# Retrieval block on eight cores: all duplicate expert rows decided at one time, and the spread matrix built by token matmuls

**Profiler page.** One profiled execution on the slowest core, in us unless ns is written; L12 is line 12 of the kernel. 1 busy time (PEld: TensorE's weight loads), 2 busy tenths in 40 slices (PEclk: granted clock), 3 DMA queues, 4 the chain that ended last, 5 costly groups with the idle time before them and its releaser, 6 DMA issues.

```text
span 723.6 us, 6461 instructions; the slowest of 8 cores (716.4 to 723.6 us)
## 1 busy us (share of the span) xinstructions
PE 511.4 (71%) x2508; PEld 220.8 (31%) x2508; DVE 376.2 (52%) x752; ACT 85.0 (12%) x267; POOL 209.6 (29%) x135
## 2 busy tenths in 40 slices
PE   3799999998767677587943036323395878999984
PEld 0122332343212222156623034122241334444321
DVE  0400299321100100219989999999995946583002
ACT  0000010643010010021010013300132011100000
POOL 0000000000000000004384547856788743244500
PEclk9999999999998999878865556555599799989998
DMA  9999999999999999999999999999999999989993
GB/s 269 326 340 344 341 340 346 337 337 346 346 342 341 349 345 342 345 340 339 326 344 340 344 336 326 346 341 340 336 322 342 339 342 322 333 284 289 340 341 144
DMA packets 27444, 238.60 MB, mean 330 GB/s; under 512 B 4667, under 2 KB 4923, under 8 KB 5471
## 3 DMA queue, kind: packets, MB, share of 16 engines
q0 software_dynamic: 18432, 122.10, 49.8%
q1 hardware_dynamic: 8982, 116.09, 47.1%
HBM read 249.78 MB, written 0.52 MB: 346 GB/s over the span
## 4 chain that ended last, share of the span: by engine, by line
DMA 41%; DVE 31%; PE 23%; issue 2%; POOL 2%; ACT 0%; DVEq 0%; SPq 0%; POOLq 0%
DMA ring<-weights 28%; DVE ring L1341 13%; DMA ring<-exp_v,expert_v 9%; PE sc L761 8%; PE z L422 5%; DMA ring<-exp_u,expert 3%; DVE prod L1054 2%; DVE uc L1055 2%; PE z L705 2%; DVE hot_a L1220 2%; DVE claims L1226 2%; PE yps L717 1%; PE z L472 1%; POOL ring L388 1%; PE sc L676 1%
## 5 line engine op out<-in xcount | busy, mean ns | idle before, releaser
L388 POOL DMA_INDIRECT ring<-exp_u,expert x64 | 120.7, 1886 | 281.5 <-DVE expert L1209 207.0
L1341 DVE SCALAR_TENSOR_TENSOR ring<-ring,x 128x2048 f32<-128x2048 f32 x64 | 143.8, 2285 | 10.9 <-DMA ring<-exp_u,expert 10.6
L761 PE MATMUL sc<-ring,spread 128*64 128x512 f32 x512 | 126.8, 639 | 20.6 <-DMA ring<-exp_v,expert_v 20.6
L392 POOL DMA_INDIRECT ring<-exp_v,expert_v x64 | 87.4, 1366 | 71.3 <-PE sc L761 47.0
L422 PE MATMUL z<-ring,xT 128*64 128x512 f32 x384 | 91.7, 615 | 14.9 <-DMA ring<-weights 14.9
L761 PEld LDWEIGHTS sc<-ring,spread 128*64 128x64 f32 x512 | 35.6, 145 | 97.9 <-issue 64.3
L676 PE MATMUL sc<-claims,hot_a 128*128 128x128 f32 x128 | 23.0, 363 | 48.6 <-DVE claims L1226 48.6
L422 PEld LDWEIGHTS z<-ring,xT 128*64 128x64 f32 x384 | 26.5, 141 | 65.9 <-issue 43.8
L705 PE MATMUL z<-table,hot_at 128*128 128x256 f32 x128 | 39.6, 451 | 8.5 <-ACT z L912 8.5
L422 PE MATMUL z<-ring,mT 128*64 128x512 f32 x128 | 34.1, 681 | 15.3 <-DMA ring<-weights 14.6
L717 PE MATMUL yps<-posts,hot_a 128*128 128x64 f32 x128 | 20.1, 331 | 24.6 <-DVE posts L1313 24.6
(11 more groups left out here) (256 smaller groups left out, 556.7 us busy)
## 6 DMA issues: line engine op xcount, KB each, us to landing
ring<-weights SPq DMA_DIRECT2D x54, 2048.0 KB, 37.0
xT<-x_t SPq DMA_DIRECT2D x1, 1152.0 KB, 14.3
ring<-exp_u,expert POOLq DMA_INDIRECT x64, 20.7
ring<-exp_v,expert_v POOLq DMA_INDIRECT x64, 19.3
out<-y SPq DMA_DIRECT2D x2, 256.0 KB, 2.7
xT<-x_t SPq DMA_DIRECT2D x1, 384.0 KB, 3.4
par<-params SPq DMA_DIRECT2D x1, 272.0 KB, 20.4
con<-consts SPq DMA_DIRECT2D x1, 172.0 KB
```

Source lines behind the costliest of these rows:

```text
L388: pool.indirect_dma_start(ring[n % RING][:, :], None, exp_u, bass.IndirectOffsetOnAxis(ap=expert[:, unit, k:k + 1], axis=0)).then_inc(gath ...
L392: pool.indirect_dma_start(ring[n % RING][:, :], None, exp_v, bass.IndirectOffsetOnAxis(ap=expert_v[:, unit, k:k + 1], axis=0), bounds_chec ...
L761: m = pe.matmul(sc[T * e:T * e + T, b, :], spread[:, unit, k, :], w[:, c:c + B], start=False, stop=last)
L1341: dve.scalar_tensor_tensor(out=row, in0=row, scalar=1.0, in1=x2[:].rearrange("p c f -> p (c f)"), op0=ALU.mult, op1=ALU.mult, accum_out=hi ...
```

**Starting point.**

| | before |
|---|---|
| time, median of 3 runs | 723.27 us (721.35 to 724.11) |
| the profiled execution | 725.45 us, span of its slowest core 723.6 us, all cores 716.4 to 723.6 us |
| busy in the span | PE 511.4, DVE 376.2, ACT 85.0, POOL 209.6 us |
| DMA | 238.60 MB, mean 330 GB/s, busy tenths 9 in 39 of 40 slices |
| chain that ended last | DMA 41%, DVE 31%, PE 23% |
| L1341, `hidden` of one u tile, x64 | mean 2285 ns |
| L761, the matmuls of the v tiles, x512 (8 a tile) | 126.8 us |

**Computes.**

```python
def _peer_chunk(xc, w_peer_q, sub_keys_1, sub_keys_2, expert_u, expert_v):
    q = (xc @ w_peer_q).reshape(C, PEER_HEADS, 2, HALF_KEY)
    s1 = einsum('chd,nd->chn', q[:, :, 0], sub_keys_1)      # 128 keys
    s2 = einsum('chd,nd->chn', q[:, :, 1], sub_keys_2)
    v1, i1 = top_k(s1, 16); v2, i2 = top_k(s2, 16)
    cand, cidx = sums and pairs of the two lists            # 256 candidates
    best, pos = top_k(cand, 16)
    eidx = take_along_axis(cidx, pos)                       # one of 16,384 experts
    g = softmax(best)
    u = expert_u[eidx]                                      # rows of 2048 float32
    h = einsum('cd,ced->ce', xc, u)
    a = gelu(h) * g
    return einsum('ce,ced->cd', a, expert_v[eidx])
```

**Patch.**

- Claims go into 16 groups (each unit has four groups of four k), each with its own 128x128 sums. A sum in which two claims met is set to zero, and the table holds the highest name left for each expert. There is one table for all four units.
- Each pick looks up that table once. Its owner is the higher of what it found and its own name, and it is a guest if what it found is higher. So more than two slots can share a row, but two claims that meet in one group are not seen by others.
- All 64 k are decided in one `decide`, ahead of all v gathers. The order of the gathers is 46 u tiles, then u and v alternately, then v.
- The one-hots are bf16, with k as the last, unit-stride dimension. The claims are two bf16 matmuls in place of one in float32, and ScalarE makes their operands.
- `spread` is no longer laid out by VectorE: for each token (16 of them to a lot, four lots) three bf16 matmuls add the coefficients of all its slots at their owners. This is done in three phases: unit 0, unit 1, units 2 and 3.
- The loads of the weights stay pairs of tiles.

```diff
+CLASH = CLAIM + PICKS
+GROUPS = 4
+PER = TOPK // GROUPS
+PICKED = UNITS * TOPK
+PHASES = ((0, 1), (1, 2), (2, 4))
+SPAN = 2 * TOPK
+LOTS = 4
+LOT = T // LOTS
+ALONE = 46
...
-    seq = u[0] + u[1] + u[2]
-    for k in range(TOPK):
-        seq += [u[3][k], v[0][k]]
-    return seq + v[1] + v[2] + v[3]
+    all_u, all_v = sum(u, []), sum(v, [])
+    seq = all_u[:ALONE]
+    for i in range(PICKED - ALONE):
+        seq += [all_v[i], all_u[ALONE + i]]
+    return seq + all_v[PICKED - ALONE:]
...
+                if k == 0 and kind == "u":
+                    pool.wait_ge(expert_ready, unit + 1)
+                elif tile == ("v", 0, 0):
+                    pool.wait_ge(expert_v_ready, 1)
...
+                    pe.matmul(sc[:, unit % 2, c:c + NKEY], hot_a[:, :, k], claims_hi[:, k, :], start=k % PER == 0, stop=False)
+                    m = pe.matmul(sc[:, unit % 2, c:c + NKEY], hot_a[:, :, k], claims_lo[:, :, k], start=False,
+                                  stop=k % PER == PER - 1)
...
+                pe.wait_ge(rq_t_ready, min(unit + 2, UNITS))
+                for group in range(GROUPS):
+                    n = GROUPS * unit + group
+                    if n >= 2:
                         pe.wait_ge(first_t_ready, n - 1)
...
+                    for q in range(PER):
+                        m = pe.matmul(tr[:, group % 2, P * q:P * q + P], hot_a[:, :, PER * group + q], ident_b[:, :],
+                                      start=True, stop=True)
...
+            def look_up(n):
+                if n < 2:
+                    pe.wait_ge(ln_set, 8)
+                else:
+                    pe.wait_ge(look_read, n - 1)
                 pe.wait_ge(table_ready, 1)
...
+                pe.wait_ge(first_t_ready, n + 1)
+                for q in range(PER):
+                    for part in range(2):
+                        m = pe.matmul(z[:, n % 2, NKEY * q:NKEY * q + NKEY], hot_at[:, n // GROUPS, PER * (n % GROUPS) + q, :],
+                                      table[:, part, :], start=part == 0, stop=part == 1)
+                m.then_inc(looked, 1)
...
+            def post(phase, lot):
+                n = LOTS * phase + lot
+                span = TOPK * (PHASES[phase][1] - PHASES[phase][0])
+                pe.wait_ge(posts_ready, phase + 1)
+                pe.wait_ge(hot_p_ready, lot + 1)
+                if n < 2:
+                    pe.wait_ge(look_read, UNITS * GROUPS)
                 else:
...
+                    pe.wait_ge(spread_ready, n - 1)
+                for i in range(LOT):
+                    for part in range(3):
+                        m = pe.matmul(z[:, n % 2, span * i:span * i + span], hot_p[lot][:, :, i],
+                                      posts[part][:, 0:span, LOT * lot + i], start=part == 0, stop=part == 2)
                 m.then_inc(posted, 1)
...
+                    turn_first(unit - 1)
...
+                turn_first(unit)
+            for n in range(UNITS * GROUPS):
+                look_up(n)
+            turn_owners()
+            pe.wait_ge(sums_out, UNITS)
             for b in range(2):
                 pe.matmul(sc[:, b, :], alpha_i[:, :], x1[:, b, :], start=True, stop=False)
...
+            turn_coefs(0)
+            for lot in range(LOTS):
+                post(0, lot)
+            beside = {(0, 0): lambda: turn_coefs(1), (1, 0): lambda: turn_coefs(2)}
+            for phase in (1, 2):
+                for lot in range(LOTS):
+                    beside[phase - 1, 4 + 2 * lot] = lambda phase=phase, lot=lot: post(phase, lot)
             for unit in range(UNITS):
                 for k in range(TOPK):
                     if (unit, k) in beside:
                         beside[unit, k]()
                     w = slot(n_v(unit, k))
                     if k == 0:
...
+                        pe.wait_ge(spread_ready, LOTS * min(unit + 1, len(PHASES)))
...
+            def name_claims(unit):
+                act.wait_ge(second_ready, unit + 1)
+                if unit:
+                    act.wait_ge(claimed, unit)
+                for k in range(TOPK):
+                    act.activation(claims_hi[:, k, :], hot_b[unit][:, :, k], ACT.Copy, scale=float(CLAIM + P * (TOPK * unit + k)))
+                act.activation(claims_lo[:, :, :], hot_b[unit][:, :, :], ACT.Copy, scale=con[:, K_PART:K_PART + 1])\
+                    .then_inc(claims_ready, 1)
+            def claims_out(unit):
+                act.wait_ge(claimed, unit + 1)
+                act.activation(claim_sums[unit][:, :], sc[:, unit % 2, :], ACT.Copy).then_inc(sums_out, 1)
...
+            def sum_up(n):
+                act.wait_ge(look_cut, n + 1)
+                for q in range(PER):
+                    k, c = PER * n + q, NKEY * q
+                    m = act.activation(z[:, n % 2, c:c + NKEY], z[:, n % 2, c:c + NKEY], ACT.Copy, accum_out=found[:, k:k + 1])
+                m.then_inc(look_read, 1)
+            def spread_out(phase, lot):
+                n = LOTS * phase + lot
+                lo, hi = PHASES[phase]
+                act.wait_ge(posted, n + 1)
+                act.activation(spread[:, lo:hi, :, LOT * lot:LOT * lot + LOT].rearrange("p u k t -> p (u k) t"),
+                               z[:, n % 2, 0:LOT * TOPK * (hi - lo)].rearrange("p (t k) -> p k t", t=LOT), ACT.Copy)\
+                    .then_inc(spread_ready, 1)
...
+                return dve.tensor_tensor(dst[:, :, :], count_rows[:, :, :],
+                                         half_id[:, unit, half, :].unsqueeze(1).to_broadcast([P, NKEY, TOPK]), ALU.is_equal)
             def claim(unit):
                 if unit:
...
+                    dve.wait_ge(first_turned, GROUPS * unit)
+                else:
+                    dve.wait_ge(counts_ready, 1)
                 one_hot(hot_a, unit, 0).then_inc(first_ready, 1)
...
+                one_hot(hot_b[unit], unit, 1).then_inc(second_ready, 1)
+            def merge(unit):
+                dve.wait_ge(sums_out, unit + 1)
+                bank = claim_sums[unit][:, :]
+                dst = bank if unit else best_sums[:, :]
+                link(dve.scalar_tensor_tensor(out=dst, in0=bank, scalar=CLASH - 0.5, in1=bank, op0=ALU.is_lt, op1=ALU.mult))
+                if unit:
+                    link(dve.tensor_tensor(best_sums[:, :], best_sums[:, :], bank, ALU.max))
+            def make_table():
+                link(dve.tensor_reduce(top[:, :], best_sums[:].rearrange("p (g b) -> p b g", g=GROUPS), AX, ALU.max))
+                link(dve.tensor_copy(table[:, 0, :], top[:, :]))
+                dve.tensor_tensor(table[:, 1, :], top[:, :], table[:, 0, :], ALU.subtract).then_inc(table_ready, 1)
+                link(dve.memset(coef[:, :, :], 0.0))
+            def cut(n):
+                dve.wait_ge(looked, n + 1)
+                bank = z[:, n % 2, :].rearrange("p (q b) -> p q b", q=PER)
+                first = PER * (n % GROUPS)
+                dve.tensor_tensor(bank, bank, hot_b[n // GROUPS][:, :, first:first + PER].rearrange("p b q -> p q b"), ALU.mult).then_inc(look_cut, 1)
...
+            def decide():
+                all_names = con[:, K_SLOT:K_SLOT + PICKED]
+                dve.wait_ge(look_read, UNITS * GROUPS)
+                dve.tensor_tensor(owner[:, :], found[:, :], all_names, ALU.max).then_inc(owner_ready, 1)
+                dve.tensor_tensor(guest[:, :], found[:, :], all_names, ALU.is_gt)
+                link(dve.scalar_tensor_tensor(out=eid[:, :].rearrange("p (u k) -> p u k", u=UNITS), in0=half_id[:, :, 0, :],
+                                              scalar=float(NKEY), in1=half_id[:, :, 1, :], op0=ALU.mult, op1=ALU.add))
+                dve.scalar_tensor_tensor(out=expert_v[:, :], in0=guest[:, :], scalar=float(ABSENT), in1=eid[:, :],
                                          op0=ALU.mult, op1=ALU.add).then_inc(expert_v_ready, 1)
...
+            def hot_owners(lot):
+                dve.wait_ge(first_turned, GROUPS * UNITS)
+                dve.tensor_tensor(hot_p[lot][:, :, :], count_rows[:, :, :],
+                                  owner_p[:, LOT * lot:LOT * lot + LOT].unsqueeze(1).to_broadcast([P, P, LOT]), ALU.is_equal)\
+                    .then_inc(hot_p_ready, 1)
+            def mask_owners(phase):
+                lo, hi = (TOPK * unit for unit in PHASES[phase])
+                if phase:
+                    dve.wait_ge(posts_ready, phase)
+                link(dve.tensor_tensor(mask_k[:, 0:hi - lo, :].rearrange("p k (j i) -> p k j i", i=TOPK),
+                                       count_rows[:, lo:hi, :].unsqueeze(2).to_broadcast([P, hi - lo, T // TOPK, TOPK]),
+                                       owner_k[:, :].rearrange("p (j i) -> p j i", i=TOPK).unsqueeze(1)
+                                       .to_broadcast([P, hi - lo, T // TOPK, TOPK]), ALU.is_equal))
+            def weigh_slots(phase):
+                lo, hi = PHASES[phase]
+                dve.wait_ge(gelu_done, hi)
```

(148 more changed lines are left out.)

271 lines of the change are left out of this document (76 added, 195 removed).

**Effect.** The kernel now needs 2.6% more time.

The changed kernel took 743.59 us (736.87 to 747.94, 4 runs), the kernel before 723.06 us (721.35 to 724.11, 4 runs): a ratio of 1.0255 (95% interval 1.0175 to 1.0335). The ratio leaves out the run of 747.94 us, a slow one, over 1.5% above the fastest. The same kernel, measured again beside the last experiments, was at 1.0274 (1.0218 to 1.0330). So it is slower, by about 2.5%; the first interval alone leaves open whether by more than 2%. The profiled execution took 745.71 us, its slowest core 743.9 us.

A forecast was written before the change was run, and what follows sets the result against it. The prediction took the kernel to be bound by its transfers, so bytes and places where the stream thins count. 723.3 us less 7 for bytes and 5 for the late stream gave 711 us, range 701 to 721.

The forecast's parts named there:

- The term for the bytes: In the gathers, sharing rows among more than two slots leaves out around 280 more rows, 2.3 MB, about 7 us.
- The term for the late part of the stream: Between 630 and 670 us, VectorE's work on posts mostly goes, so 5 of the 6 us lost there come back.
- the one on VectorE ahead of the decision: While u tiles arrive, VectorE's lag stays about as it was and the ring of 14 tiles covers it; no time added.
- the strongest way to the other side: 576 token matmuls and ScalarE's 64 claim copies fill the ring, stopping the stream 20 us: 731 us; slower by over 0.5%: 0.10.

**Why the prediction was wrong.**

I had forecast 711 us (701 to 721) from 723 us, with a chance of 0.10 that the kernel would be slower by over 0.5%; 743.6 us was measured, a ratio of 1.0255 to the kernel before.

The term for the bytes was right in kind and a little small. I had estimated that sharing rows among more than two slots would leave out 280 further rows (200 to 450), 7 us; it left out 372, 3.05 MB of 122.10, or 9.0 us at 340 GB/s.

The term for the late part of the stream was right. I had expected 5 us back between 630 and 670 us, where VectorE used to prepare the last posts; the stream rose from 289 to 342 GB/s there, which is 6 us.

The step that failed is the one on VectorE ahead of the decision: that its lag would stay about as it was while u tiles arrive, and that the ring of 14 tiles would cover it. The sum had no term for it. The tile to watch is the 46th u tile: it frees the slot for the 60th gather, and behind it only about every second slot waits for VectorE, as the others held v tiles, which TensorE uses. VectorE's work up to its end did stay the same, 182.2 us busy against 184.1. But I priced its operations and not its waits. In the kernel before, VectorE makes nearly everything itself and has u tiles to reduce while TensorE answers: 5 us idle in 189. The change gives the claims (each pick writing its name for its expert) to ScalarE, 7.2 us a unit in 17 operations, and adds round trips over TensorE. Right behind these it puts VectorE's `weigh` (the softmax, which waits for an exponential queued on ScalarE behind the claim copies), `claim` (the next one-hots) and `merge` (the sums of the claims): 37 us idle in 219.

ScalarE's 16 claim copies of 128 elements took 5.2 us, 0.33 us from one to the next and 0.42 us for each by itself; one copy of 2048 elements took 1.99 us. The small ones thus cost far more for each element, but they also read with a step of 16 elements where the large one has unit step, and no run separates that step from a fixed cost of each instruction. The Trainium skill, page VectorE: DVE Perf Modes, section on the TRN2 errata, has 350 cycles for a ScalarE copy of 128 elements, by estimate 0.29 us at the 1.2 GHz that it gives for the engine; the 0.42 us of this trace is longer.

The same claims stood ahead of TensorE's queries of units 2 and 3, and the latter ended 20 us later (386.6 against 366.8 us). The weights of these queries hold ring slots that u tiles wait for, and gathers were not issued for 15.8 and 19.2 us. I had named this (the ring full behind ScalarE's claim copies and the token matmuls) as the strongest way to the other side, at 731 us. The claim copies had their part in it; the token matmuls did not show as a cost, as all of them are still there in the reordered kernel below, which took 721 us. The 731 us were short by 13 us, because I counted one stop of 20 us and no waits of VectorE behind it.

The main cause of the slowdown is thus the order and not the work: VectorE's idle time and the late route queries ahead of the 46th u tile. With every operation of the change kept, the queries of all units first, and VectorE's list laid so that it has tiles to reduce in its waits, the kernel took 720.97 us against 744.63 for the change as made, on the same chip: 0.9974 of the kernel before (0.9950 to 0.9997) instead of 1.0274. From the other side, the kernel before with nothing added but a hold of TensorE, so that its queries of units 2 and 3 came 7 and 17 us later, took 731.8 us (1.0109). With dummy copies of ScalarE put in front of `weigh`, for which VectorE waited 18.5 us, it took 738.1 us (1.0195); there the queries of unit 3 came 9 us late as well, so this is mostly and not purely VectorE's idle time. How the slowdown divides between the two causes no run shows, as each brings on some of the other.

The order gives the loss back, and not the forecast: at 0.9974 the reordered kernel gains 2 us where the forecast had 12. The time to the 46th tile and the end go together, with gaps. From the first instruction of VectorE's retrieval, the tile took 189 us in the kernel before, 219 in the changed one, 197 with the new order. 723.6 + 8 - 9 - 6 = 716.6 for the last, whose slowest core took 717.6 us; 723.6 + 30 - 9 - 6 = 738.7 for the changed one, whose slowest core took 743.9 us. The close first sum is in part luck: counted from the start of the span, the tile ended only 4.7 us later in the reordered kernel and 28.3 us later in the changed one (516.4 and 540.0 against 511.7 us), and the sums are 713.3 and 736.9 us, 4 and 7 us short. These are not traced.

Two partial repairs, on a chip where the kernel before took 732.1 us, show that half of the new order is not enough. With the queries first and VectorE's list laid less well, 1.0154: a new hole of 65 GB/s opened where VectorE ran 17.5 us through cuts (masking the looked-up rows), decision and posts without freeing a tile. With only some of VectorE's waits put behind u tiles, 1.0162: the hole of the late queries stayed, at 129 GB/s.

What stays open: even with the new order some 8 us of the 15 that bytes and the late stream give are lost again between 450 and 550 us (312 and 310 GB/s). VectorE is busy 48 of 50 us in the first half of that, and its 16 cuts take 16.3 us in all, 6 of them there; a cheaper cut or fewer of them was not tried. In the second half it waits 7.6 us for u tiles, so there it is not what holds the stream. Nor was the price of the claim copies measured by itself, with each of them made twice.

**What to carry to other kernels.**

Where an engine frees the slots of a ring that feeds the transfers, add up its elapsed time up to the slot that matters, work and waits, not its busy time; a change that leaves its work the same but adds round trips to other engines can cost most of their time. Here 18.5 us of waits put into the old kernel cost 14 to 16 us, about 0.8 us for each. Put each wait of such an engine behind work that is already at hand, and let no run of its list go by without a freed slot for longer than the tiles ahead can cover; 17.5 us was too long here. Whoever releases other slots of the same ring, here TensorE with the last weights, comes before work that only the next stage needs.

**What I had not expected of the hardware.**

- A tensor_tensor on 128x512 with a float32 operand in PSUM took 692 ns with its bf16 operand at unit stride (each run of 128 elements read twice) and 1065 ns (1061 to 1068) with that operand at a step of 16 elements. The layout that made the one-hots cheaper (2286 to 1225 ns) made each cut dearer by 373 ns, 16 times.
- Splitting a float32 matmul with a one-hot into two bf16 ones gained little: the claims of unit 3, 32 bf16 matmuls of 128x128, took TensorE 5.5 us in a stretch with a granted clock of 0.50 (its 1.2 GHz level), and the 16 float32 ones of the kernel before (32 in its trace) 6.45 us in one of 0.57. The clock has its part in such numbers: the 16 float32 ones of unit 1 took 4.5 us at 0.81.
